# Norms in a two-block transformer kernel: token sums as 128x4 columns, compression products in one block

## What was changed

A token sum is now made of four products for each chunk, one for each 128 tokens: the 128x128 piece of data is stationary and one column of ones moves, which leaves the sums of 512 tokens as 128x4 columns. Mean, root and reciprocal work on these 128x4. `widen` spreads a 128x4 back to 128x512 by four products, a broadcast column against the identity. VectorE's adding of the last three chunks goes away. In the RMS norms within the tiles, `widen` stands inside the next tile (before its chunk 1; chunk 5 for the norm of v), and the wide reciprocal is copied into `RSTD`; elsewhere VectorE reads it from PSUM. The conv norm keeps the old form. `first_tiles` waits for the low half only ahead of the product that reads it. The compression's products follow tiles 5 and 7 in one block.

```diff
+COL_MEAN, COL_STD, COL_RSTD = 0, TT, 2 * TT
+        COL = sb("COL", [P, 4 * TT])
 # ScalarE: root
-                act.activation(STD[:], PS[:, bank, :], ACT.Sqrt, ...).then_inc(n_std, 1)
+                    act.activation(COL[:, COL_STD:COL_STD + TT], PS[:, bank, 0:TT], ACT.Sqrt, ...).then_inc(n_std, 1)
 # TensorE
             def project(i, c, bank=None, beside=None):
                 for k in range(DC):
+                    if beside and k == beside[0]:
+                        widen(*beside[1:])
...
+            def sum_tokens(buf, n, bank, final):
+                for t in range(TT):
+                    last = pe.matmul(PS[:, bank, t:t + 1], buf[:, n, t * P:(t + 1) * P], tab("ones")[:, 0:1],
+                                     start=(n == 0 and t == 0), stop=(final and t == TT - 1))
+                return last
+            def widen(nm, col, bank):
+                pe.wait_ge(n_col, WIDE[nm])
+                for t in range(TT):
+                    last = pe.matmul(PS[:, bank, t * P:(t + 1) * P], COL[:, col + t:col + t + 1].to_broadcast([P, P]),
+                                     tab("identity"), start=True, stop=True)
+                last.then_inc(n_wide, 1)
             def sum_squares(buf, n, bank, nm, final):
-                last = pe.matmul(PS[:, bank, :], tab("ones"), buf[:, n, :], start=(n == 0), stop=final)
+                    last = sum_tokens(buf, n, bank, final)
             def first_tiles(i, fill, tiles, buf=None, nm=None):
-                        pe.wait_ge(h_lo, fill + k + 1)
+                        pe.wait_ge(h_hi, fill + k + 1)
                         pe.matmul(PS[:, b, :], WH[:, b, w], HH[:, k, :], start=(k == 0), stop=False)
-                        pe.matmul(PS[:, b, :], WH[:, b, w], HL[:, k, :], start=False, stop=False)
-                        last = pe.matmul(PS[:, b, :], WL[:, b, w], HH[:, k, :], start=False, stop=(k == DC - 1))
+                        pe.matmul(PS[:, b, :], WL[:, b, w], HH[:, k, :], start=False, stop=False)
+                        pe.wait_ge(h_lo, fill + k + 1)
+                        last = pe.matmul(PS[:, b, :], WH[:, b, w], HL[:, k, :], start=False, stop=(k == DC - 1))
             def layer_norm(nm):
-                sum_rows(X, 0, [(n, x_ready, XR[nm] + n + 1) for n in range(FIRST)], n_add, (n_part, PART[nm] + 1))
-                for n in range(FIRST):
-                    sum_squares(NB2, n, 3, nm, False)
-                sum_squares(NB2, FIRST, 3, nm, True, (n_part, PART[nm] + 2))
+                for n in range(DC):
+                    pe.wait_ge(x_ready, XR[nm] + n + 1)
+                    last = sum_tokens(X, n, 0, n == DC - 1)
+                last.then_inc(n_add, 1)
+                widen("mean_" + nm, COL_MEAN, 1)
+                for n in range(DC):
+                    sum_squares(NB2, n, 2, nm, n == DC - 1)
+                widen(nm, COL_RSTD, 3)
...
-                tile(5, hidden(0))
+                tile(5)
+                hidden(0)
                 tile(6)
                 turn_gla_keys()
-                tile(7, hidden(1))
+                tile(7)
+                hidden(1)
 # VectorE
+            def inverse_root(nm):
                 dve.wait_ge(n_std, NORM[nm][1] + 1)
-                dve.reciprocal(rstd[:], STD[:])
+                dve.reciprocal(COL[:, COL_RSTD:COL_RSTD + TT], COL[:, COL_STD:COL_STD + TT]).then_inc(n_col, 1)
+            def keep_rstd(nm):                 # even, f0, odd, f1
+                dve.wait_ge(n_wide, WIDE[nm])
+                dve.tensor_copy(RSTD[:], PS[:, 3, :])
             def layer_norm(nm, fill, slot=None):
-                for n in range(FIRST + 1, DC):
...
+                dve.wait_ge(n_add, ADD[nm])
+                dve.tensor_scalar(COL[:, COL_MEAN:COL_MEAN + TT], PS[:, 0, 0:TT], 1.0 / D, None, ALU.mult).then_inc(n_col, 1)
                 if slot:
                     split_lo(0, slot)
-                mean(0, D, n_add, ADD[nm] + FIRST + 1)
-                centre(X, range(DC))
-                squares_part(NB2, FIRST, nm)
-                spread(nm)
+                dve.wait_ge(n_wide, WIDE["mean_" + nm])
+                centre(X, range(DC), PS[:, 1, :])
+                inverse_root(nm)
+                dve.wait_ge(n_wide, WIDE[nm])
```

More of the change, by code:

```diff
@@ L109 @@
 TAB_FILL = (-SMALL - (TAB_COLS + 7) // 8 * 32) % ROW_BYTES // 4
-SCOPE_FILL = (-((VEC_COLS + 7) // 8 * 32) - 64) % ROW_BYTES // 4
+SCOPE_FILL = (-((VEC_COLS + 7) // 8 * 32) - 128) % ROW_BYTES // 4
 UNIT0 = [PAIRS, PAIRS + 2 * NSA_PAIRS]
 UNITS = 2 * NSA_PAIRS
-FIRST = 5
-ADD = {n: 2 * HC + (FIRST + 1) * i for i, n in enumerate(f"ln{a}_{l}" for l in range(DEPTH2) for a in (1, 2))}
+LAYER_NORMS = [f"ln{a}_{l}" for l in range(DEPTH2) for a in (1, 2)]
+ADD = {n: 2 * HC + 1 + i for i, n in enumerate(LAYER_NORMS)}
 ORDER = (2, 3, 4, 5, 6, 7, 0, 1)
-CENT = {n: 2 * HC + DC * i for i, n in enumerate(ADD)}
-PART = {n: 1 + 2 * i for i, n in enumerate(ADD)}
+CENT = {n: 2 * HC + DC * i for i, n in enumerate(LAYER_NORMS)}
+WIDE = {k: i + 1 for i, k in enumerate(["even", "v", "f0", "odd", "f1", "final"]
+                                       + [k for n in LAYER_NORMS for k in ("mean_" + n, n)])}
+COL_MEAN, COL_STD, COL_RSTD = 0, TT, 2 * TT
 NORM, _at = {}, 0
@@ L356, in program @@
         n_sq = sem("n_sq")
-        n_part = sem("n_part")
+        n_col = sem("n_col")
+        n_wide = sem("n_wide")
         n_sum = sem("n_sum")
@@ L570, in root @@
                 act.wait_ge(n_sum, n + 1)
-                act.activation(STD[:], PS[:, bank, :], ACT.Sqrt, scale=1.0 / width, bias=eps).then_inc(n_std, 1)
+                if nm == "conv":
+                    act.activation(STD[:], PS[:, bank, :], ACT.Sqrt, scale=1.0 / width, bias=eps).then_inc(n_std, 1)
+                else:
+                    act.activation(COL[:, COL_STD:COL_STD + TT], PS[:, bank, 0:TT], ACT.Sqrt, scale=1.0 / width, bias=eps)\
+                       .then_inc(n_std, 1)
             def rows_hi(buf, base):
@@ L810, in layer_norm @@
                 squares(NB2, X, range(DC), n_cent, CENT[nm])
-                root(nm, 3, D)
+                root(nm, 2, D)
                 bias = nm.replace("_", "_b")
@@ L1085, in project @@
                         last.then_inc(tile_done, 1)
-                    if beside:
-                        beside(k)
             def add_rows(i, c, rh, rl, first, final, frees=None, order=ORDER):
@@ L1102, in add_rows, with sum_rows, sum_squares @@
                 last.then_inc(tile_done, 1)
-            def sum_rows(buf, bank, waits, done, part=None):
+            def sum_rows(buf, bank, waits, done):
                 for q, (n, *wait) in enumerate(waits):
                     pe.wait_ge(*wait)
[L1109 to L1117, removed]
-                last = pe.matmul(PS[:, bank, :], tab("ones"), buf[:, n, :], start=(n == 0), stop=final)
+                    pe.matmul(PS[:, bank, :], tab("ones"), buf[:, n, :], start=(q == 0), stop=(q == len(waits) - 1))\
+                      .then_inc(done, 1)
+            def sum_tokens(buf, n, bank, final):
[9 more added lines that the diff above has]
+                last.then_inc(n_wide, 1)
+            def sum_squares(buf, n, bank, nm, final):
+                pe.wait_ge(n_sq, NORM[nm][0] + n + 1)
+                if nm == "conv":
+                    last = pe.matmul(PS[:, bank, :], tab("ones"), buf[:, n, :], start=(n == 0), stop=final)
+                else:
+                    last = sum_tokens(buf, n, bank, final)
                 if final:
@@ L1132, in first_tiles @@
                         w = slice(k * P, (k + 1) * P)
+                        pe.wait_ge(h_hi, fill + k + 1)
+                        pe.matmul(PS[:, b, :], WH[:, b, w], HH[:, k, :], start=(k == 0), stop=False)
+                        pe.matmul(PS[:, b, :], WL[:, b, w], HH[:, k, :], start=False, stop=False)
                         pe.wait_ge(h_lo, fill + k + 1)
-                        pe.matmul(PS[:, b, :], WH[:, b, w], HH[:, k, :], start=(k == 0), stop=False)
-                        pe.matmul(PS[:, b, :], WH[:, b, w], HL[:, k, :], start=False, stop=False)
-                        last = pe.matmul(PS[:, b, :], WL[:, b, w], HH[:, k, :], start=False, stop=(k == DC - 1))
+                        last = pe.matmul(PS[:, b, :], WH[:, b, w], HL[:, k, :], start=False, stop=(k == DC - 1))
                         if k == DC - 1:
@@ L1144, in _, with tile @@
             first_tiles(0, H_FILL["even"], 1, NB, "even")
-            def tile(s):
+            def tile(s, beside=None):
                 if s >= 2:
                     pe.wait_ge(e_z, s - 1)
-                project(0, s)
+                project(0, s, beside=beside)
             def taps(part):
@@ L1160, in taps @@
                         last.then_inc(e_conv3, 1)
-            for s in range(1, 12):
+            tile(1, (1, "even", COL_RSTD, 3))
+            for s in range(2, 12):
                 tile(s)
@@ L1168, in _ @@
                 sum_squares(NB, n, 3, "v", n == HC - 1)
-            tile(13)
```

(81 more changed lines are left out.)

## The program it belongs to

```python
h = rms_norm(x, norm_g)                     # x * rsqrt(mean(x*x) + 1e-6) * g: even, odd, two FFNs, final
mu  = jnp.mean(xf, -1, keepdims=True)       # layer_norm_2: twice in each of two layers of block 2
var = jnp.mean(jnp.square(xf - mu), -1, keepdims=True)
y   = ((xf - mu) * lax.rsqrt(var + 1e-5)) * g + b
hid = gelu(tb.reshape(B, G, n_cmp, 32 * 64) @ w1)   # compress(): keys and values, 2 heads, 31 blocks
```

## Where the time went without the edit

| what | value |
|---|---|
| time, median of 3 (lowest to highest) | 2591.74 us (2590.53 to 2593.21) |
| the profiled execution's own time | 2597.57 us |
| its span | 2595.8 us |
| mean granted TensorE clock | 0.98 |
| busy: PE, PEld, DVE, ACT, POOL | 95%, 75%, 55%, 42%, 2% |
| chain that ended last | PE 82%, DVE 8%, ACT 7%, issue 2%, DVEq 1% |

### One profiled run, no edit

The page is one execution under the profiler, slowest core; times in us unless marked ns, Lnnn a source line. Parts: engine busy times, 40 slices in busy tenths (PEclk is TensorE's granted clock), DMA queues, the critical chain, the costliest instruction groups (busy, mean ns, idle before and its releaser), DMA issues.

```text
span 2595.8 us, 33416 instructions
## 1 busy us (share of the span) xinstructions
PE 2463.1 (95%) x11814; PEld 1938.8 (75%) x11814; DVE 1417.6 (55%) x2298; ACT 1087.1 (42%) x1649; POOL 51.7 (2%) x64
## 2 busy tenths in 40 slices
PE   8989999998998999999988989999989889899997
PEld 6667888877777788886766668888857666688885
DVE  5876777236763777724367664244263774532434
ACT  4534444237883544413445443223154543431322
POOL 0000000000000000000011000000000210000000
PEclk9999999999999999999999999999999989999999
DMA  4212333321222233333211113333322112233331
GB/s 170 62 45 89 95 95 95 97 88 57 65 65 68 87 97 97 94 97 113 66 49 41 43 63 97 97 97 97 97 86 66 33 33 81 65 97 97 95 97 68
DMA packets 57422, 210.38 MB, mean 81 GB/s; under 512 B 6478, under 2 KB 6880, under 8 KB 56960
## 3 DMA queue, kind: packets, MB, share of 16 engines
q1 hardware_dynamic: 56736, 204.51, 25.7%
q0 software_dynamic: 608, 4.81, 0.5%
HBM read 207.20 MB, written 2.10 MB: 81 GB/s over the span
## 4 chain that ended last, share of the span: by engine, by line
PE 82%; DVE 8%; ACT 7%; issue 2%; DVEq 1%; DMA 0%; SPq 0%; ACTq 0%
PE PS L1081 14%; PE PS L1083 14%; PE PS L1082 14%; PE PS L1097 10%; PE PS L1099 10%; PE PS L1098 10%; PE PS L1118 2%; ACT PT L720 1%; PE PS L1256 1%; ACT RT L732 1%; ACT PB L714 1%; DVE RSTD L1658 1%; DVE PB L1886 1%; DVE WL L1635 1%; PE PS L1109 1%
## 5 line engine op out<-in xcount | busy, mean ns | idle before, releaser
L1635 DVE TENSOR_TENSOR WL<-RAW,WH 128x1024 fp32r<-128x1024 f32 x376 | 462.4, 1230 | 650.4 <-ACT WH L555 649.8
L555 ACT ACTIVATE WH<-RAW 128x1024 fp32r<-128x1024 f32 x376 | 397.5, 1057 | 819.4 <-PE PS L1099 560.9
L1081 PE MATMUL PS<-HH,WH 128*128 128x512 f32 x1792 | 713.3, 398 | 2.0 <-DVE WL L1635 1.9
L1083 PE MATMUL PS<-HH,WL 128*128 128x512 f32 x1792 | 699.6, 390 | 0.0
L1082 PE MATMUL PS<-HL,WH 128*128 128x512 f32 x1792 | 699.4, 390 | 0.0
L1081 PEld LDWEIGHTS PS<-HH,WH 128*128 128x128 f32 x1792 | 338.0, 189 | 77.8 <-issue 6.9
L1083 PEld LDWEIGHTS PS<-HH,WL 128*128 128x128 f32 x1792 | 337.4, 188 | 71.3
L1082 PEld LDWEIGHTS PS<-HL,WH 128*128 128x128 f32 x1792 | 338.0, 189 | 70.4 <-issue 3.4
L1099 PE MATMUL PS<-MH,WL 128*128 (+1 forms) x864 | 336.1, 389 | 0.0
L1097 PE MATMUL PS<-MH,WH 128*128 (+1 forms) x864 | 336.1, 389 | 0.0
L1098 PE MATMUL PS<-ML,WH 128*128 (+1 forms) x864 | 336.1, 389 | 0.0
(11 more groups left out here) (273 smaller groups left out, 2568.6 us busy)
## 6 DMA issues: line engine op xcount, KB each, us to landing
RAW<-wstream SPq DMA_DIRECT2D x376, 512.0 KB, 3.6
W<-cmp_w POOLq DMA_DIRECT2D x2, 2048.0 KB, 8.8
X<-xt SPq DMA_DIRECT2D x4, 512.0 KB, 6.8
out<-X SPq DMA_DIRECT2D x8, 256.0 KB, 2.0
TAB<-tables SPq DMA_DIRECT2D x1, 1871.5 KB, 12.9
WS<-spatial_w SPq DMA_DIRECT2D x1, 512.0 KB, 8.7
BS<-spatial_b SPq DMA_DIRECT2D x1, 256.0 KB, 9.2
PW<-pool_w POOLq DMA_DIRECT2D x2, 128.0 KB, 2.4
```

The source lines that it names most:

```text
L555: act.activation(WH[:, b, :], RAW[:, b, :], ACT.Copy).then_inc(w_hi, 1)
L1081: pe.matmul(PS[:, bank, :], WH[:, b, w], HH[:, k, :], start=(k == 0), stop=False)
L1083: last = pe.matmul(PS[:, bank, :], WL[:, b, w], HH[:, k, :], start=False, stop=(k == DC - 1))
L1635: dve.tensor_tensor(WL[:, b, :], RAW[:, b, :], WH[:, b, :].bitcast(F32), ALU.subtract).then_inc(w_lo, 1)
```

## A guess before measuring

The prediction took TensorE to bound the kernel (95% busy, 82% of the chain of waits). Its terms summed to 49 us less, of which it counted 46, giving 2546 us, with 2530 to 2563 as the range.

## Measured

The edit cost 2.3% of the run time.

The changed kernel takes 2651.19 us (median of 4 runs, 2647.90 to 2653.78), the one before 2592.47 us (2590.53 to 2594.21): ratio 1.0227, 95% interval 1.0211 to 1.0242. It is slower by 59 us, where 46 us less was forecast. One of the ten executions with the old layer norms, further on, took 5011.18 us; the median given there counts it, the ratio does not.

A forecast was written before the change was run, and what follows sets the result against it.

The forecast's parts named there:

- The price of a pass: Token sums: a load of 128 columns takes about 0.052 us, so eight loads make 0.42 us a chunk.
- Layer norms: Serial chain through VectorE and ScalarE at each layer norm: scaled rows start 6 us sooner, four times, 24 us less.
- Final norm: Serial chain at the final norm: loses about 4 us of the same kind as the layer norms.
- RMS norms within the tiles: Sums within the tiles: free 3 us of TensorE each, VectorE's pace leaves about 2; 8 us less for four.
- The norm of v: Norm of v: takes 3 us of reciprocal off VectorE, which the conv taps wait for; 3 us less.
- Compression in one block: Compression's products: one block in place of 0.8 us inserts saves about 2.5 us, four times, 10 us less.
- The other side: First tiles behind norms: one-column products leave TensorE at 1.2 GHz, 288 products give back 58 us, about 2601 us; slower 0.03.

## Afterwards

### Why the prediction was wrong

**Main cause.** The prediction was 46 us less, and the kernel took 59 us more. The token sums became streams of products that move one column, and in such a stream the granted clock fell from 2.4 to 1.2 GHz although TensorE was busy throughout. A pass (one record: a weight load and the columns that move against it) then takes 0.213 in place of 0.111 us. A layer norm makes 128 such passes, and the gap that it leaves between big products grew from 20.2 to 32.7 us; four layer norms add 47.3 of the 50.4 us between the two profiled executions. With 128 columns moved in place of one, and nothing else altered in loads, order or waits, the clock stayed at 1.00, the gap was 20.8 us, and the kernel took 2591.67 us instead of 2651.19. Of the 11.9 us between these two gaps, the two streams of sums make 10.1 (24.80 us against 14.71), and the two spreadings of a 128x4 to 128x512, which run at the same low clock, make 1.8 (2.08 against 1.16 each). With the old layer norms and final norm put back it took 2599.97 us.

Of the clock gate, the Trainium skill ("TensorE: Matmul & The Clock Gate", "What's actually happening") says that a hardware block sets the engine's clock, 1.2 or 2.4 GHz, by how busy the engine has been of late. The trace agrees on the two levels, and on the fall in the kernel before, where TensorE had nothing to do at the end of the first layer norm (stretch and its us, then busy us and records of PE, PEld, DVE, ACT, POOL, then the granted clock, the DMA share and GB/s):

```profile
1530.00:1532.00 2.00, 0.00 (x0) 0.00 (x0) 2.00 (x1) 0.00 (x0) 0.00 (x0) 1.00 0.00 0
1532.00:1534.00 2.00, 0.00 (x0) 0.00 (x0) 1.91 (x2) 0.00 (x0) 0.00 (x0) 0.52 0.00 0
...
1536.00:1538.00 2.00, 2.00 (x5) 1.47 (x6) 2.00 (x4) 2.00 (x5) 0.00 (x0) 0.50 0.00 0
```

It differs where busy is taken as a profile counts it: in the changed kernel the records show 2.00 of 2.00 us busy at 0.50, and the measurement decides.

**The price of a pass** was the step that failed first. The prediction took 0.052 us for a load of 128 columns, from 16 loads in 0.97 us, and so 0.42 us for the sum of a chunk, or 3.4 us for the 64 passes of eight chunks. They took 7.3 and 7.4 us where the clock held, with 128 columns moving, and 11.0 and 13.8 in the changed kernel. Those 16 loads have 64 rows and start in pairs, one on either half of the partitions, 0.007 us apart; from pair to pair it is 0.11 us, so seven such steps and the 0.19 us of the last load make 0.97. The fitting row was in the same trace, transposes whose stationary operand is 128x128 (weight loads, start us and us):

```profile
1396.38 1.07 PEld L1248 LDWEIGHTS PS<-TAB,PB 128*128 128x128 f32 x10 [1.86 <-DVE PB L1886]
```

Ten loads in 1.07 us are 0.107 each, and the token sums measured 0.111 to 0.112 at the full clock, with one column moved or 128. The Trainium skill ("TensorE: Matmul & The Clock Gate", "LDWEIGHTS (loading the stationary operand)") says that a load goes by its columns and not its rows; 128 columns are about 107 ns, by an estimate from its formula. These rows agree. The Trainium skill ("TensorE: Matmul & The Clock Gate", "The mechanism") also says that a load for another row group is pulled ahead of products in flight. The pairs agree: both loads of a pair start while the products of the pair before still run.

**Layer norms.** The prediction took 6 us off each. With 0.112 us a pass, 64 passes are 7.2 us, more than the 4.46 us of five wide sums and the 1.02 us of the sixth. So even at the full clock the longer sums ate what the small root and reciprocal gave back: the gap is 20.8 us against 20.2.

**Final norm.** The prediction took 4 us off. Its gap is 3.4 us longer in the change, and 1.2 us shorter at the full clock.

**RMS norms within the tiles.** The prediction took 2 us off each, as the sums would free TensorE. At the full clock a step of one chunk's sums and its three big products took 1.59 us in place of 1.55, so nothing was freed: the first up-projection stage took 247.83 us with 128 columns moving, 247.86 before, and 250.87 in the change.

**The norm of v.** The prediction took 3 us off, for a reciprocal on VectorE that the conv taps wait for. That reciprocal of 3.36 us did leave VectorE, but with 128 columns moving the even block's output product began only 0.5 us earlier (162.87 us against 163.42). VectorE waited longer for TensorE's tile instead. These are its waits from 60 to 160 us, with 128 columns moving and then before (us in total, times, longest):

```profile
DVE ZE L1735 <- PE PS L1093: 8.4, 3, 7.6
```

```profile
DVE ZE L1710 <- PE PS L1083: 4.9, 3, 4.1
```

**Compression in one block.** The prediction took 10 us off, and that part alone measured some 10 us less (2583.53 against 2594.04): eight inserts of 0.80 us became one block of 3.92, four times.

**The other side.** The prediction named the clock, with a chance of 0.03 for all slower outcomes, and kept it out of its sum; as the way to the other side it charged it to the big products behind the norms, 58 us. That price failed: the kernel before begins those products at 0.50 too (stretches above), and the up-projection behind the first layer norm took 90.0 us in the change, 90.0 with 128 columns moving and the clock at 1.00, and 89.7 before. The low clock cost its time in the small products themselves.

What stays open: with 128 columns moving, the kernel is some 8 us slower by its median than the compression block alone (2591.67 and 2583.53). Their profiled executions are equally long (spans 2586.3 and 2586.6 us), so the traces don't show where these 8 us lie; the one profiled is the second fastest of its ten, the other the slowest of its five. The new order in the first tiles was not run by itself. How many moved columns are enough to hold the clock was not run either, and a product that moves more columns also writes more: the run changed both at once.

### What to carry to other kernels

Price a small product by a row whose stationary operand has the same rows and columns: here loads on half the rows overlapped in pairs, and their mean was half of a full load's. Before a wide product is turned into many narrow ones, look at the granted clock as well as at the busy time; here an engine that was busy all the time ran at half speed. When a serial chain is shortened on one engine, add up what the engine that takes over its work needs, first at the full and then at the low clock.

### What the runs showed of the hardware

More work was faster: 64 passes that each move 128 columns took 7.3 and 7.4 us, and the same 64 with one column 11.0 and 13.8 us, since the clock stayed at 1.00 in the first case and fell to 0.50 in the second. At the same clock the two take the same time for a pass, 0.111 to 0.112 us. Runs of eight one-column passes between big products left the clock at 1.00 (first up-projection), and it fell in the 24 at their end. The compression's 128 passes of 31 columns, 3.9 us in one block, also left it at 1.00.
